# Weight sums of the down products made ahead, and one low part in five moved to GpSimd

**Profile.** How to read it: one execution, slowest core, us unless ns; L and a number is a source line. 1 busy time by engine, 2 the same in 40 slices (tenths; PEclk the granted TensorE clock), 3 DMA queues, 4 the chain that set the end, 5 groups by cost and what they waited for, 6 DMA issues and landing times.

```text
span 2790.2 us, 36063 instructions
## 1 busy us (share of the span) xinstructions
PE 2713.7 (97%) x13022; PEld 2228.3 (80%) x13022; DVE 1776.0 (64%) x2041; ACT 1132.6 (41%) x1874; POOL 1406.1 (50%) x782
## 2 busy tenths in 40 slices
PE   8999999999999999999999999999998999998999
PEld 6888788888788888778887777778876888887876
DVE  7888642335966666987835446893359433338896
ACT  4256622242433333433414425553456333333434
POOL 4323212214699998732566331543254878876142
PEclk9999999999999999999999999999999999999999
DMA  4101222111122223240422110332023222224403
GB/s 152 38 23 39 99 92 90 38 44 62 62 75 90 82 75 137 97 136 33 156 92 91 46 39 24 135 117 80 23 92 127 83 90 74 84 90 151 151 1 136
DMA packets 84198, 233.51 MB, mean 84 GB/s; under 512 B 8432, under 2 KB 8688, under 8 KB 83312
## 3 DMA queue, kind: packets, MB, share of 16 engines
q1 hardware_dynamic: 73824, 199.06, 21.0%
q10 hardware_dynamic: 10256, 32.86, 3.2%
HBM read 193.62 MB, written 38.27 MB: 83 GB/s over the span
## 4 chain that ended last, share of the span: by engine, by line
PE 70%; issue 13%; DVE 9%; POOL 4%; ACT 2%; DMA 1%; ACTq 0%; SPq 0%; POOLq 0%; DVEq 0%
PE products L870 20%; PE others L1331 14%; PE products L1331 12%; PE products L1403 5%; PE others L1403 4%; POOL w_lo L672 2%; PE products L964 1%; PE others L870 1%; PE products L1266 1%; DVE w_lo L3216 1%; DMA w_raw<-wstream 1%; DVE act_lo L3211 1%; DVE work L2686 1%; PE products L993 1%; POOL w_hi L669 1%
## 5 line engine op out<-in xcount | busy, mean ns | idle before, releaser
L669 POOL TENSOR_TENSOR w_hi<-w_raw,small 128x1024 fp32r<-128x1024 f32 x54 | 110.3, 2043 | 586.9 <-PE products L870 329.8
L870 PE MATMUL products<-act_hi,w_hi 128*128 128x512 f32 x864 | 347.1, 402 | 1.5 <-DVE act_lo L2642 1.3
L870 PE MATMUL products<-act_lo,w_hi 128*128 128x512 f32 x864 | 338.4, 392 | 0.0
L728 POOL TENSOR_TENSOR w_lo<-w_raw,w_hi 128x512 fp32r<-128x512 f32 x200 | 305.9, 1534 | 64.3 <-ACT w_hi L2132 64.3
L870 PE MATMUL products<-act_hi,w_lo 128*128 128x512 f32 x864 | 338.1, 391 | 0.0
L672 POOL TENSOR_TENSOR w_lo<-w_raw,w_hi 128x1024 fp32r<-128x1024 f32 x94 | 251.5, 2675 | 144.0 <-ACT w_hi L2485 139.8
L870 PEld LDWEIGHTS products<-act_hi,w_hi 128*128 128x128 f32 x864 | 163.0, 189 | 42.4 <-issue 7.4
L2132 ACT ACTIVATE w_hi<-w_raw 128x512 fp32r<-128x512 f32 x240 | 146.1, 626 | 117.8 <-PE products L1331 51.2
L870 PEld LDWEIGHTS products<-act_hi,w_lo 128*128 128x128 f32 x864 | 163.0, 189 | 34.7
L870 PEld LDWEIGHTS products<-act_lo,w_hi 128*128 128x128 f32 x864 | 163.3, 189 | 31.2
L964 PE MATMUL products<-act_hi,w_hi 128*128 128x512 f32 x408 | 166.0, 407 | 8.5 <-DVE act_lo L3671 4.9
(11 more groups left out here) (619 smaller groups left out, 7268.4 us busy)
## 6 DMA issues: line engine op xcount, KB each, us to landing
w_raw<-wstream SPq DMA_DIRECT2D x155, 512.0 KB, 3.4
w_raw<-wstream SPq DMA_DIRECT2D x168, 256.0 KB, 2.6
parked_hidden<-work SPq DMA_DIRECT2D x40, 512.0 KB, 3.0
raw<-wstream SPq DMA_DIRECT2D x28, 512.0 KB, 7.5
raw<-parked_hidden SPq DMA_DIRECT2D x20, 512.0 KB, 6.6
work<-parked_hidden SPq DMA_DIRECT2D x20, 512.0 KB, 7.6
work<-xT ACTq DMA_DIRECT2D x16, 512.0 KB, 8.9
work<-wstream SPq DMA_DIRECT2D x12, 512.0 KB, 6.0
```

The source lines that it names most:

```text
L669: pool.tensor_tensor(w_hi[:, slot, :], w_raw[:, slot, :], zeros, ALU.add)\
L728: pool.tensor_tensor(ring_lo[slot], part_source[(n - 1) % 7], ring_hi[slot].bitcast(F32), ALU.subtract)\
L870: last = pe.matmul(out[:, c], a[:, ws, w], x[:, k, c], start=(k == 0 and i == 0), stop=(k == KT - 1 and i == 2))
```

**Timings so far.**

| what | before |
|---|---|
| median of 3 runs | 2802.05 us (2798.27 to 2802.47) |
| profiled execution, its own time | 2792.09 us |
| its span | 2790.2 us |
| TensorE busy (PE) | 2713.7 us, 97% |
| VectorE busy (DVE) | 1776.0 us, 64% |
| ScalarE busy (ACT) | 1132.6 us, 41% |
| GpSimd busy (POOL) | 1406.1 us, 50% |
| transfers | 233.51 MB, mean 84 GB/s |

**Reference program.**

```python
def conv_glu(hn, w_up, conv_f_w, conv_f_b, w_down):          # first block
    up = hn @ w_up
    gate = jax.nn.gelu(causal_dwconv(up[..., :D_FF], conv_f_w, conv_f_b), approximate=False)
    return (gate * up[..., D_FF:]) @ w_down
...
        u = rms_norm(h, g_ffn_pre[l])                        # second block
        y = (jax.nn.silu(u @ w_gate[l]) * (u @ w_up[l])) @ w_down[l]
        h = h + rms_norm(y, g_ffn_post[l])
```

**Change tried.** The weight sums of the down products are no longer made during the down products. For `ffn1` GpSimd makes them earlier, between its weight splits from the query products to the first feed-forward products, five chunks of them at one place in the cross attention. For `ffn2` VectorE makes them during the gate and up products, one chunk's sums in each chunk. Each chunk's two weight blocks are loaded, turned into sums in place, and stored to `parked_sums`; the down products load them from there, with one more block (`corner`) from the weights. GpSimd's own work in the down products is then the low part of the weights of the first four units and of the third unit of each step (`POOL_UNITS`, 17 of 70 units), and VectorE no longer makes those. In the diff the loading and storing for `ffn1`, renamed semaphores and counts are left out.

```diff
-POOL_LOWS = 4
+POOL_UNITS = [_u for _u in range(UNITS) if _u < 4 or _u % ROUND == 2]
...
+        parked_sums = nc.dram_tensor("parked_sums", (BLOCKED, 2, P, T), F32, kind="Internal").ap()
...
+        upper_of = lambda i, k: by_k(down_upper[i])[:, :, :, k, :]
+        lower_of = lambda i, k: by_k(down_lower[i])[:, :, :, k, :]
...
-        down_source = lambda name, s_, i: (a11(i), a12(i), spare_w(name, i), a21(i), a11(i), a12(i), a22(i))[s_]
+        down_source = lambda name, s_, i: (upper_of(i, 0), upper_of(i, 1), lower_of(i, 0), upper_of(i, 1), upper_of(i, 0), lower_of(i, 1),
+                                           spare_w(name, i))[s_]
+        sums_at = {"ffn1": W[:, 18:20, :], "ffn2": W[:, 0:2, :]}
+        sum_block = lambda name, n, k: by_k(halves(sums_at[name][:, n, :]))[:, :, :, k, :]
...
 SyncE, ffn2: loads and stores of the blocks beside the gate and up products
+                def move_block(c):
+
+                    at = c * 6 + (of.b0 - again - 6)
+                    for n in range(2):
+                        sp.dma_start(W[:, n, :], ap["wstream"][at + (4 + n)]).then_inc(s("block_moved"), 16)
+
+                def park_sums(c):
+
+                    sp.wait_ge(s("factor_made"), of.weight_sum(c, 0))
+                    sp.dma_start(parked_sums[c + (-1)].rearrange("n p t -> p n t"), sums_at[name]).then_inc(s("parked_moved"), 16)
...
 SyncE, down products: what the units' tiles are loaded from
                 def down_tiles_lower(i, r):
 
-                    at = of.b0 - again + 6 * (ROUND * r + i) + 5
                     k, _n = tile_loaded(n0, "lower", i, r)
-                    sp.dma_start(down_lower[i], halves(ap["wstream"][at])).then_inc(s(f"x_in{k}"), 16)
+                    sp.dma_start(down_lower[i], halves(parked_sums[ROUND * r + i, 0])).then_inc(s(f"x_in{k}"), 16)
+
+                def down_sums(i, r):
+
+                    k, _n = tile_loaded(n0, "sums", i, r)
+                    sp.dma_start(down_upper[i], halves(parked_sums[ROUND * r + i, 1])).then_inc(s(f"x_in{k}"), 16)
+
+                def down_corner(i, r):
+
+                    at = of.b0 - again + 6 * (ROUND * r + i) + 5
+                    k, _n = tile_loaded(n0, "corner", i, r)
+                    sp.dma_start(spare_w(name, i), by_k(halves(ap["wstream"][at]))[:, :, :, 1, :]).then_inc(s(f"x_in{k}"), 16)
...
 GpSimd, from the query products to ffn1
-            split_blocks(BLOCK0["q1"] + 2, BLOCK0["ffn1"] + 4)
+            def weight_sums(n):
+
+                up_, low_ = (lambda k: sum_block("ffn1", 0, k)), (lambda k: sum_block("ffn1", 1, k))
+                pool.wait_ge(s("block_moved"), 32 * (n + 1))
+                pool.tensor_tensor(low_(1), low_(0), low_(1), ALU.add).then_inc(s("parts_summed"), 1)
+                pool.tensor_tensor(low_(0), up_(0), low_(0), ALU.subtract).then_inc(s("parts_summed"), 1)
+                pool.wait_ge(s("parts_summed"), 4 * n + 1)
+                pool.tensor_tensor(up_(0), low_(1), up_(0), ALU.subtract).then_inc(s("parts_summed"), 1)
+                pool.wait_ge(s("parts_summed"), 4 * n + 3)
+                pool.tensor_tensor(up_(1), up_(1), up_(0), ALU.subtract).then_inc(s("parts_summed"), 1)
+
+            q0 = BLOCK0["q1"]
+            for b in range(q0 + 2, BLOCK0["ffn1"] + 4):
+                split(b, b // 2, b % 2)
+                for n in {2: (0,), 4: (1,), 6: (2,), 9: range(3, 8), 10: (8,), 12: (9,)}.get(b - q0, ()):
+                    weight_sums(n)
...
 GpSimd, down products
-                for u in range(POOL_LOWS):
+                for u in POOL_UNITS:
                     down_low(u)
-                for r in range(ROUNDS):
-                    for i in range(ROUND):
-                        down_sum(0, r, i)
-                        down_sum(1, r, i)
-                    for i in range(ROUND):
-                        down_sum(2, r, i)
-                    for i in range(ROUND):
-                        down_sum(3, r, i)
...
 VectorE, ffn2: gate and up products
+                def weight_sums(c, second):
+
+                    up_, low_ = (lambda k: sum_block(name, 0, k)), (lambda k: sum_block(name, 1, k))
+                    if not second:
+                        dve.wait_ge(s("block_moved"), of.blocks_moved(c))
+                        dve.tensor_tensor(low_(1), low_(0), low_(1), ALU.add).then_inc(s("factor_made"), 1)
+                        dve.tensor_tensor(low_(0), up_(0), low_(0), ALU.subtract).then_inc(s("factor_made"), 1)
+                    else:
+                        dve.wait_ge(s("factor_made"), of.weight_sum(c, -3))
+                        dve.tensor_tensor(up_(0), low_(1), up_(0), ALU.subtract).then_inc(s("factor_made"), 1)
+                        dve.wait_ge(s("factor_made"), of.weight_sum(c, -1))
+                        dve.tensor_tensor(up_(1), up_(1), up_(0), ALU.subtract).then_inc(s("factor_made"), 1)
+
                 def pair(c, j):
 
                     before = (c, 0) if j else (c + (-1), 1)
                     scaled(*before)
                     gate_first(c, j)
                     hidden(*before)
+                    if j and not conv_tiles:
+                        weight_sums(c, False)
                     up_second(c, j)
                     gate_second(c, j)
+                    if j and not conv_tiles:
+                        weight_sums(c, True)
                     up_first(c, j)
...
 VectorE, down products
-                    if u >= POOL_LOWS:
+                    if u not in POOL_UNITS:
                         slot = down_slot(u)
                         dve.wait_ge(s("parts_high"), of.down_high(u))
                         dve.tensor_tensor(by_o(down_lo[slot]), down_source(name, s_, i), by_o(down_hi[slot]).bitcast(F32), ALU.subtract)\
```

More of the change, by code:

```diff
@@ L145, in __init__ @@
         self.first_high = (14 * BLOCKED + UNITS + 4) * n
-        self.first_split = (14 * BLOCKED + POOL_LOWS + 4) * n
-        self.first_copied, self.first_summed = 6 * BLOCKED * n, (8 * BLOCKED + SUMS) * n
+        self.first_split = (14 * BLOCKED + len(POOL_UNITS) + 4) * n
+        self.first_copied, self.first_summed = 6 * BLOCKED * n, 8 * BLOCKED * n + SUMS
         self.first_loaded, self.first_gate = (2 * BLOCKED + 1) * n, FF0[name]
         self.first_stored = 2 * BLOCKED * n
-        self.factors_high, self.factors_low, self.factors_made = (20 + UNITS + 2) * n, (16 + 2 * UNITS - POOL_LOWS + 2) * n, (16 + SUMS) * n
+        self.factors_high, self.factors_low, self.factors_made = (20 + UNITS + 2) * n, (16 + 2 * UNITS - len(POOL_UNITS) + 2) * n, (16 + SUMS) * n
+        self.first_weight_sum, self.weight_sums = self.factors_made + 16, SUMS * n
+        self.sums_moved = 2 * BLOCKED * n + 8 * n
+        self.sums_parked = BLOCKED * n + 2 * n
     def quarters(self, c, n):
@@ L176, in down_split @@
     def down_split(self, u):
-        return self.first_split + 14 * BLOCKED + (u if u < POOL_LOWS else u - UNITS + POOL_LOWS) + 1
+        return self.first_split + 14 * BLOCKED + (POOL_UNITS.index(u) if u < UNITS else u - UNITS + len(POOL_UNITS)) + 1
     def down_high(self, u):
@@ L186, in summed, with weight_sum, blocks_moved, sums_stored @@
         return c * 8 + (self.first_summed - 8 + n)
-    def down_summed(self, n):
-        return self.first_summed + 8 * BLOCKED + n
+    def weight_sum(self, c, n):
+        return c * 4 + (self.first_weight_sum + n)
+    def blocks_moved(self, c):
+        return c * 32 + 16 * self.sums_moved
+    def sums_stored(self, c):
+        return c * 16 + 16 * (self.sums_parked + 1)
     def loaded(self, c, unit):
@@ L203, in factor_low @@
     def factor_low(self, u):
-        return self.factors_low + 16 + u + 1 + max(0, u + 1 - POOL_LOWS) + 2 * (u > LAST_LOW)
+        return self.factors_low + 16 + u + 1 + sum(v not in POOL_UNITS for v in range(u + 1)) + 2 * (u > LAST_LOW)
     def factor_made(self, n):
-        return self.factors_made + 16 + n
+        return self.first_weight_sum + self.weight_sums + n
 def unit_of(u):
@@ L218 @@
 FACTOR_SUM_AT = {(_n, _r, _i): _at + 1 for _at, (_u, _n, _r, _i) in enumerate(FACTOR_SUMS)}
[L221 to L227, removed]
+TILE_SEM = {(_kind, _i): _k for _i in range(5) for _kind, _k in (("first", _i), ("sums", _i), ("second", 5 + (_i > 1)), ("lower", 7), ("corner", 7))}
+TILES_OF = [3, 3, 3, 3, 3, 2, 3, 10]
+TILES_LATER = {"first": 1, "sums": 0, "second": 0, "lower": 5, "corner": 0}
 def tile_loaded(ffn, kind, i, r):
     k = TILE_SEM[kind, i]
-    return k, 32 + 16 * TILES_OF[k] * (ROUNDS * ffn + r + 1) + 16 * ffn
+    return k, 32 + 16 * (TILES_OF[k] * (ROUNDS * ffn + r + 1) - TILES_LATER[kind]) + 16 * ffn
 def x_loaded(k, n):
@@ L492, in program @@
         spare_x = lambda name, i: spare[name][5 + i]
-        a11, a12 = lambda i: by_k(down_upper[i])[:, :, :, 0, :], lambda i: by_k(down_upper[i])[:, :, :, 1, :]
-        a21, a22 = lambda i: by_k(down_lower[i])[:, :, :, 0, :], lambda i: by_k(down_lower[i])[:, :, :, 1, :]
```

(126 more changed lines are left out.)

**After the run.** Faster: a run takes 1.3% less time than it did.

The kernel after takes 2765.3 us (median of 4 runs, 2762.1 to 2765.8); the kernel before took 2800.2 us beside it (4 runs, 2798.1 to 2802.5). The ratio is 0.9873, with a 95% interval of 0.9856 to 0.9890: 35 us faster.

The account below looks back on a forecast made before the run. The prediction took TensorE to bound the down products of both layers, though not fully, as it waits for VectorE's low parts. From 2802 us it took 24 us of gain and added 2 us of loss: 2780 us, between 2768 and 2795.

Parts of the forecast that it names:

- GpSimd costs VectorE about 1.1 us for each operation beside it: Down products: VectorE's subtraction takes 0.68 us alone, 1.77 beside a GpSimd sum; 27 fewer collisions, up to 30 us of VectorE time.
- Some 28 us can be had: Both layers' down products: TensorE's 21.7 us idle plus about 2 + 4 us of lost clock; 24 us taken as gain.
- idle term: Both layers' down products: TensorE stood idle for 8.5 + 13.2 = 21.7 us.
- The 13 low parts taken off VectorE just where it evacuates a finished step: Each stretch of down products: 13 low parts go to GpSimd, moving 13 x 0.68 = 9 us of work off VectorE.
- 2 us lost in the first layer: Cross attention: five blocks, 73 us in GpSimd's 66.5 us wait, make next weights some 7 us late and slow VectorE: 2 us.
- feared loss of 32 us in the cross attention: Strongest way to slower: 20 sums stretch VectorE's chain 1.1 us each, late weights cost 10 us; about 2814 us; slower 0.05.
- No cost: Second layer's up and gate products: VectorE makes 40 sums, busy 106 of 280 us, TensorE never idle: no time lost.

**Why the forecast had the direction and not the size.**

The main cause of the measured outcome: GpSimd's weight sums ran beside VectorE's subtractions and stretched them from 0.68 to about 1.77 us. VectorE was then full (25.00 of 25 us in the worst slice, from 2555 us on), TensorE waited for its low parts (20.2 of its 21.7 us of idle time in the down products), and its clock fell after the longest waits. With the sums made elsewhere the down products of both layers took 387.8 instead of 416.4 us in the profile, and the kernel 2765.3 instead of 2800.2 us. What shows it: with the sums made ahead, but the 13 low parts that go to GpSimd in each layer left on VectorE, the kernel took 2762.1 us; with 40 GpSimd operations for each layer added to that, whose results nobody reads, it took 2800.2 us.

Point by point:

- **"GpSimd costs VectorE about 1.1 us for each operation beside it" had the mechanism right; that the sum came out was in part luck.** VectorE's busy time in the first layer's down products, the last chunk included, was forecast to fall from 204 to 166 us and fell to 164.9 us. Two errors offset each other there. With the 80 sums gone and the 13 low parts left on VectorE, its busy time in the 70 units of both layers fell from 367.7 to 297.2 us, which is 0.88 us for each sum and not 1.1. The 13 low parts on GpSimd took 6 to 7 us more off VectorE in each layer, where 1.1 us for each of them would have added 13 x 1.1 - 9 = 5 us. Of the operations compared, those with both inputs in SBUF are stretched: before the change the low parts of the weights took 674 to 1787 ns, while the additions of finished steps, one input of which is in PSUM, took 669 to 689 ns throughout. The Trainium skill, "SBUF — State Buffer", section "Who interferes with whom", says this as a rule: a VectorE instruction with two SBUF inputs contends with a GpSimd instruction that reads SBUF, since its second input comes through the read interface that the two share. The trace agrees, 1.77 us against 0.68.
- **"Some 28 us can be had", of which 24 were taken into the sum, was the step that failed: a term of the right kind, sized too small.** The forecast added TensorE's idle time, 21.7 us, and 6 us for the clock, read off the rounded means of 0.99 and 0.98 over windows that reached beyond the down units. A stretch of down units with no wait at all takes 190.5 us (measured with the sums ahead and the low parts on VectorE). The trace of the kernel before had that number: in the second layer's gate and up products TensorE, never idle, makes 1,237 products in 280.00 us, and at that pace the 840 of a stretch take 190.1 us. So the two stretches had 416.4 - 2 x 190.5 = 35.4 us to give. The idle term was right; the loss inside TensorE's busy time was 197.0 + 197.7 - 381.0 = 13.7 us, not 6. The change took 28.6 of the 35.4 us, where the forecast took 24 of 28. With 28.6 in place of 24 the forecast's sum gives 2775 us, which its range still holds; the rest of the way to 2765.3 us is the 2 us of loss that did not come, 1.6 us outside the two stretches, 2 us of the kernel before (2800.2 and not 2802 us beside the kernel after), and nearly 5 us by the trace's place among the runs.
- **How the clock adds to the waits.** In the kernel before, TensorE was busy for only 1.42 of the 4 us from 1152 us on, and in the next slice of 4 us the granted clock was 0.60, a mixture of its two levels of 1.2 and 2.4 GHz. Slices of 25 us show three such dips before, two of 0.93 and one of 0.86, together 0.28 x 25 = 7 us of lost clock; after there is one, of 0.94. How the other half of the 13.7 us divides was not measured. These are slices of the kernel before, the last of them the worst of those of 25 us (busy PE, PEld, DVE, ACT, POOL, then clock):

```profile
1152.00:1156.00 4.00, 1.42 (x6) 0.67 (x4) 4.00 (x6) 1.16 (x3) 3.92 (x4) 1.00 0.00 0
1156.00:1160.00 4.00, 3.50 (x10) 2.78 (x10) 4.00 (x4) 3.03 (x5) 4.00 (x3) 0.60 0.00 0
1160.00:1164.00 4.00, 4.00 (x19) 3.27 (x18) 4.00 (x3) 1.16 (x3) 4.00 (x3) 0.97 0.00 0
...
2555.00:2580.00 25.00, 17.70 (x59) 12.35 (x58) 25.00 (x21) 5.86 (x11) 20.75 (x13) 0.86 0.00 0
```

- **The 13 low parts taken off VectorE just where it evacuates a finished step were counted into the gain, and give none.** Without that part the kernel took 2762.1 us, with it 2765.3 us, at ratios to the kernel before of 0.9872 [0.9845, 0.9900] and 0.9873 [0.9856, 0.9890]. Moved alone, with the sums left where they were, it gave 9 us (0.9966 [0.9954, 0.9978]). In the trace of that run VectorE is nearly as busy and TensorE idle as long as before, and 3.3 us less of TensorE's busy time is all that the two stretches show; where the rest of the 9 us lies stays open.
- **"2 us lost in the first layer" was wrong, by little.** The five blocks in the cross attention were forecast at 73 us and took 66.0 us, because the store and the load of a block took 8.9 to 10.0 us together and not 12. So they just filled GpSimd's wait of 66.5 us: it was ready 0.61 us before the next weights could be split. From one step at 386 us of the span, ahead of all that is changed, to the first down unit the three traces with these sums took 727.1 to 727.8 us, the two without 727.2 and 728.4 us. The feared loss of 32 us in the cross attention did not come.
- **"No cost" in the second layer was right for the gate and up products and missed a cost behind them.** TensorE stayed busy for 280 of 280 us while VectorE made the sums, but at the start of the down products VectorE waited 6.8 us for the last sums to be stored, and TensorE 3.2 us for VectorE; in the slice of 25 us from 2543 us on the granted clock was 0.94. The second layer's stretch took 196.2 us, 5.7 us more than one without a wait, and that is most of the 6.8 us that the change left of the 35.4. With the 13 low parts back on VectorE the wait is there too, 4.0 us.
- **The trace and the timed runs differ.** The profiled spans differ by 30.2 us, the medians by 34.9. The kernel before scattered: 19 more runs of it took 2790.4 to 2805.3 us, and the profiled one, at 2792.1 us, was near their lower end; the four runs after lie within 3.7 us. A gain summed from that one trace and taken off the median was therefore some 5 us short, and the lower end of the range, 2768 us, left no room for it.

**What to carry to other kernels.**

Before giving GpSimd elementwise work, look at what VectorE does at that moment: if it subtracts or adds two SBUF operands, price the work at what it adds to VectorE (here up to 1.1 us, and 0.88 us on average, for a sum of 128 x 512), and move it to where VectorE has slack, even at the cost of a store and a load. Read what a stretch can give back from its product count at the pace of undisturbed products (840 at 0.226 us here), not from TensorE's idle time alone: the time lost inside its busy time was two thirds as long again. Where results are parked in memory, look at the last store: what reuses its buffer waits for it, here 6.8 us. And when one trace stands for runs that scatter, see where among them it lies before a range is drawn.

**What was not expected of the hardware.**

GpSimd and VectorE slowed one another: while the unread sums ran, operations took about 1.6 us on GpSimd (1.28 us for a sum in the cross attention) and 1.76 us on VectorE (0.68 us alone), and in one slice of 25 us VectorE was busy for 25.00 us with only 22 operations. Each engine then finished one operation every 1.7 us, a little less than the 1.28 + 0.68 = 1.96 us that the two would take one after the other. The mean granted clock was 0.990 to 0.993 in the 10 runs with these unread sums and 0.994 to 0.996 in the 4 without them.
